# Expert stages of a two-block transformer kernel: PSUM bank of the gathered weights, and the order of two small steps around it

### What is the reference?

```python
def hier_moe(xn, w_group, b_group, w_expert, b_expert, w_gate, w_up, w_down):
    ...
    g_w, g_idx = lax.top_k(g_prob, 1)
    ...
    e_w, e_idx = lax.top_k(e_prob, TOPK_IN_GROUP)
    e_w = e_w / jnp.sum(e_w, axis=-1, keepdims=True)
    comb = g_w * e_w
    expert_id = g_idx * EXPERTS_PER_GROUP + e_idx
    cw = jnp.einsum('tk,tke->te', comb, jax.nn.one_hot(expert_id, N_EXPERTS, dtype=jnp.float32)).astype(xt.dtype)
    hid = jax.nn.silu(jnp.einsum('td,edf->tef', xt, w_gate)) * jnp.einsum('td,edf->tef', xt, w_up)
    y = jnp.einsum('tef,efd->td', hid * cw[:, :, None], w_down)
    return y.reshape(b, s, d)
```

### What does the change do?

On TensorE the bank for `cws` is now taken from banks 4 and 5 and those for the turned `GA` from banks 6 and 7, outside the rotation of eight. The weights are gathered right after the first pair's hidden rows are turned, and `GA` is turned after that. ScalarE copies the turned hidden rows before the turned `GA`. VectorE copies `CWS` ahead of its `take()` and no longer behind it.

```diff
                 def gather_weights():
-                    b = bank("cws", l, by=[("cws", l)])
+                    b = bank("cws", l, by=[("cws", l)], of=(4, 5))
...
                 def turn_gather():
                     for t in range(TT):
-                        b = bank("gt", l, t, by=[("gt", l, t)])
+                        b = bank("gt", l, t, by=[("gt", l, t)], of=(6, 7))
...
                 gather()
-                turn_gather()
                 turn_all()
                 gather_weights()
+                turn_gather()
                 down_all()
...
+                turn_hidden(0)
                 for t in range(TT):
                     e.wait_ge(*at("gtx", l, t))
                     e.activation(GT3[:, :, tok(t)], ps("gt", l, t)[:, 0:384].rearrange("p (a n) -> p a n", a=3), ACT.Copy,
                                  scale=1.0).then_inc(up("act", ("gt", l, t)))
-                turn_hidden(0)
                 take()
...
                 turn_hidden(0)
-                take()
                 e.wait_ge(*at("cwx", l))
                 e.tensor_copy(CWS[:, :, :], ps("cws", l)[:, 0:123].rearrange("p (a n) -> p a n", a=3)).then_inc(up("dve", ("cws", l)))
+                take()
                 beyond(l)
```

### Where does the old version spend its time?

The page is one execution under the profiler, slowest core; times in us unless marked ns, Lnnn a source line. Parts: engine busy times, 40 slices in busy tenths (PEclk is TensorE's granted clock), DMA queues, the critical chain, the costliest instruction groups (busy, mean ns, idle before and its releaser), DMA issues.

```text
span 1397.9 us, 15618 instructions
## 1 busy us (share of the span) xinstructions
PE 1283.3 (92%) x5907; PEld 1036.7 (74%) x5907; DVE 977.8 (70%) x1307; ACT 743.4 (53%) x1057; POOL 16.0 (1%) x35
## 2 busy tenths in 40 slices
PE   7989999899998888989999979998987889899996
PEld 5876677788887776778888768877766667788885
DVE  4567876698987778568989774677766396446564
ACT  6364545577776665347767664332334264444342
POOL 0000000000000000000000000000001000000000
PEclk9996999999999987999999999999998999999998
DMA  8430133499995412348999852577765543355530
GB/s 348 153 156 30 35 151 128 173 371 348 355 364 211 162 61 81 146 177 304 366 352 364 298 192 91 211 301 272 280 244 200 200 181 121 106 181 226 225 152 30
DMA packets 41162, 291.70 MB, mean 209 GB/s; under 512 B 4717, under 2 KB 5104, under 8 KB 6272
## 3 DMA queue, kind: packets, MB, share of 16 engines
q1 hardware_dynamic: 40176, 287.82, 53.9%
q0 software_dynamic: 768, 2.49, 0.6%
q10 hardware_dynamic: 144, 0.39, 0.1%
HBM read 289.64 MB, written 1.05 MB: 208 GB/s over the span
## 4 chain that ended last, share of the span: by engine, by line
PE 79%; DVE 13%; ACT 5%; issue 2%; DMA 0%; DVEq 0%; ACTq 0%; SPq 0%
PE ps L416 21%; PE ps L418 21%; PE ps L417 21%; DVE wl L1408 4%; ACT wh L1035 2%; PE ps L434 2%; PE ps L534 2%; DVE AR L1582 1%; ACT XN L1047 1%; PE ps L858 1%; PE ps L683 1%; PE ps L684 1%; PE ps L600 1%; PE ps L512 1%; PE ps L535 1%
## 5 line engine op out<-in xcount | busy, mean ns | idle before, releaser
L1408 DVE TENSOR_TENSOR wl<-ring,wh 128x2048 fp32r<-128x2048 f32 x232 | 529.1, 2289 | 168.5 <-ACT wh L1035 164.8
L1035 ACT ACTIVATE wh<-ring 128x2048 fp32r<-128x2048 f32 x232 | 441.3, 1913 | 106.5 <-PE ps L418 106.5
L416 PE MATMUL ps<-wh,XH 128*128 128x512 f32 x1040 | 416.7, 401 | 20.5 <-DVE wl L1408 13.1
L418 PE MATMUL ps<-wh,XL 128*128 128x512 f32 x1040 | 408.4, 393 | 0.0
L417 PE MATMUL ps<-wl,XH 128*128 128x512 f32 x1040 | 407.6, 392 | 0.0
L416 PEld LDWEIGHTS ps<-wh,XH 128*128 128x128 f32 x1040 | 196.9, 189 | 66.9 <-issue 16.1
L418 PEld LDWEIGHTS ps<-wh,XL 128*128 128x128 f32 x1040 | 196.7, 189 | 43.1
L417 PEld LDWEIGHTS ps<-wl,XH 128*128 128x128 f32 x1040 | 197.4, 190 | 37.9
L416 PE MATMUL ps<-wh,HT 128*128 128x512 f32 x360 | 146.2, 406 | 22.3 <-DVE wl L1408 8.6
L418 PE MATMUL ps<-wh,HT 128*128 128x512 f32 x360 | 143.5, 399 | 0.0
L417 PE MATMUL ps<-wl,HT 128*128 128x512 f32 x360 | 143.1, 397 | 0.0
(11 more groups left out here) (292 smaller groups left out, 1317.9 us busy)
## 6 DMA issues: line engine op xcount, KB each, us to landing
ring<-stream_dram SPq DMA_DIRECT2D x272, 1024.0 KB, 5.5
H<-x_dram SPq DMA_DIRECT2D x2, 512.0 KB, 5.4
out_dram<-XN SPq DMA_DIRECT2D x2, 512.0 KB, 2.7
XN<-ag_dram POOLq DMA_DIRECT2D x1, 768.0 KB, 4.5
AR<-pT_dram POOLq DMA_DIRECT2D x2, 256.0 KB, 2.8
AR<-g_final_dram POOLq DMA_DIRECT2D x1, 512.0 KB, 3.9
C<-cols_dram ACTq DMA_DIRECT2D x1, 385.0 KB, 5.1
ring<-stream_dram SPq DMA_DIRECT2D x2, 144.0 KB, 2.4
```

Source lines behind the costliest of these rows:

```text
L416: e.matmul(o, ah, bh, start=start, stop=False)
L418: return e.matmul(o, al, bh, start=False, stop=stop)
L1035: e.activation(wh[:, k % WBUF, :], ring[:, n % RING, :], ACT.Copy, scale=1.0).then_inc(up("whi", ("whi", k)))
L1408: e.tensor_tensor(wl[:, k % WBUF, :], ring[:, n % RING, :], h.bitcast(F32), ALU.subtract).then_inc(up("wlo", ("wlo", k)))
```

### What were the times without the change?

| what | value |
|---|---|
| median time | 1399.66 us |
| the profiled execution: its time, its span | 1399.89 us, 1397.9 us |
| TensorE matmul busy | 1283.3 us (92%) |
| VectorE busy | 977.8 us (70%) |
| ScalarE busy | 743.4 us (53%) |
| chain that ended last, by engine | PE 79%, DVE 13%, ACT 5%, issue 2% |
| layer 0: last gather matmul starts; six transposes of `GA` start; four of the hidden rows start | 247.70; 248.34; 249.00 us |
| layer 0: granted TensorE clock, 254.7 to 257 us and 260 to 263 us | 0.50 and 0.97 |
| layer 1: the same steps, with the first `down_all` matmul at | 622.51 us |

### What did the forecast say?

TensorE was taken to bound the expert stages, standing still for a VectorE copy behind a split. An earlier start (5.2 us) plus the kept clock (3.9 us) made 9.1 us, 1390.6 us; predicted 1391.0 us, range 1388.5 to 1396.0.

### Did it help?

The edit hardly moved the run time (-0.43%).

Measured beside each other, the changed kernel took 1394.76 us (median of 6 runs, 1390.52 to 1396.31) and the kernel before 1401.37 us (6 runs, 1397.87 to 1404.22). The ratio is 0.9957 with a 95% interval of 0.9936 to 0.9978: faster by 3 to 9 us, by 6 us as the best value. The same two programs timed again gave a ratio of 0.9973 (0.9958 to 0.9988).

A forecast was written before the change was run, and what follows sets the result against it.

The forecast's parts named there:

- The start of the down matmuls: Expert stages: down sums start near 252.2 and not 254.8, set by TensorE's own order; 2.6 us a layer, 5.2 us.
- The clock: Expert stages: with a gap of about 1 us the granted clock stays, giving 2.6 us (layer 0) and 1.3 us (layer 1).
- the clock falls anyway: Expert stages: the gap and the small matmuls, being light work, lower the clock; about 5 us of gain are left.
- The later split: Next chunk's split moves about 2.4 us later but ends near 257, its matmuls start near 260.5; costs nothing.
- The shifted rotation of banks: After each expert stage the rotation shifts by three banks; taken as neutral within 1 us.
- the way to a slower time: Later attention stages and gated layers: TensorE waits for banks still being read, near 1404 us; slower by over 0.3% 0.03.

### Why was the prediction right on the time and wrong on the clock?

Below, the mark is the start of the last pair of gather matmuls in an expert stage, and the down matmuls are the 24 that multiply the hidden rows of the first pair of experts by their down weights.

**The main cause.** The kernel got faster because TensorE no longer stands still in front of the first pair's down matmuls, for a copy of 0.28 us that stood behind a 2.29 us split on VectorE. The copy freed the PSUM bank that one of the down sums needed. Before, the first down matmul came 7.09 and 7.05 us after the mark (layer 0, layer 1), with a wait of 3.92 and 3.88 us for the copy; after the change it came at 4.46 and 4.67 us. That is 2.63 + 2.38 = 5.0 us of the 6 us (3 to 9) that the kernel gained. Two runs show that this wait made the difference: with only the copy moved ahead of the split and every bank as before, the distance was 3.85 and 3.81 us and the kernel took 1394.02 us against 1401.46 us; with everything as changed but the copy back behind the split, it was 4.46 us in both layers and the kernel took 1395.57 us against 1401.46 us. Either part is enough, and both together (1394.76 us against 1401.37 us) brought no more than one that these runs could tell.

**The start of the down matmuls: right.** The forecast said that TensorE's own order would then set the start, behind a shorter bank wait ahead of the gathered weights, 2.6 us earlier a layer, 5.2 us in all. It was 2.63 + 2.38 = 5.0 us. The wait ahead of the gathered weights was 1.25 us where the forecast had "about 1 us".

**The clock: the step that failed.** The forecast said that with a gap of only about 1 us the clock would stay up, and booked 2.6 and 1.3 us for it. It fell in both layers of the changed kernel's profile, to 0.50 (1.2 GHz). In layer 0 the 24 down matmuls took 7.17 us where they had taken 8.08, a gain of 0.9 us and not 2.6; in layer 1 it was 6.95 us against 6.96, a gain of nothing and not 1.3. The sum is then 5.0 + 0.9 = 5.9 us where 9.1 were forecast, and the measured ratio gives 6 us (3 to 9). That the two agree so closely is luck: a second profile of the changed kernel saved 7.6 us in the two stages. The forecast time was 1391.0 us, 1388.5 to 1396.0, and the 1394.76 us lie inside it, though the clock term failed, because the range had room for that: the forecast had said that about 5 us are left if the clock falls anyway. That case is what came.

The runs show this of the clock. After waits of 3.9 us (before, two layers) and of 2.37 us (an added wait, one layer) it fell each time. With the same 1.25 us wait (three profiles, six layers) it fell in four, layer 0 each time and layer 1 once, and held in two. With the copy alone moved ahead of the split, waits of 0.69 and 0.64 us, it held in both layers. With the wait filled by five 512-column matmuls it held in both layers, the down matmuls took 5.56 us, and the kernel took 1393.74 us beside 1396.45 us for the changed one (their intervals overlap); it held in one more layer that was filled in the same way. With other banks and no wait ahead of the gathered weights, but all the light work of 41 and 128 columns, it held in both layers too (5.56 and 5.52 us).

Together the clock fell in seven of nine layers with a wait of 1.25 us or more, and in none of seven with at most 0.69 us, and four of these seven had all the light matmuls and no filling. If the falls after the 1.25 us waits were chance alone, all four would lie in those six of the thirteen layers about one time in fifty. So the low clock follows the standing still, as far as 16 layers tell. Whether light matmuls help a wait of 1.25 us to bring it about wasn't tried, nor is it shown what decides between the fall and none: the same 1.25 us can pass unharmed or cost up to 1.6 us.

The Trainium skill, page "TensorE: Matmul & The Clock Gate", section "A second HAM failure mode: psum-queue depth-cycling", describes a kernel in which TensorE idles briefly between groups while it goes through PSUM banks, often enough that its clock goes down and up. The trace here agrees in kind, with one wait a layer and not one between all groups: a bank wait of 1.25 us came ahead of a fall in four layers of six.

**The later split: right.** The split that the copy used to stand behind was forecast to move later and end near 257 us, at no cost. It ended at 258.67 us in a profile in which the stage began 1.56 us later, and the matmuls that read it began near 263.6 us (12 of 0.23 us after 260.89).

**The shifted rotation of banks: right, as far as seen.** The change takes three banks out of the rotation in each expert stage, so later stages get other banks. The forecast took this as neutral within 1 us, and named as the way to a slower time that later stages would wait for banks still being read. From the first gate and up matmul of layer 1's gathered tokens to the end the kernel took 768.4 us before and 769.4 us after, and 767.6 us with the copy alone moved and the old rotation; five further profiles with a shifted rotation lie between 767.0 and 769.7 us. If there is a cost it is about 1 us.

**What stays open.** Timed a second time, the changed kernel was only 3.4 us faster than the kernel before (1.7 to 5.9 us by the interval), less than the 7.6 us that its profile of that time saved inside the two stages. Single executions scatter by more than that in stages that the change doesn't touch. The attention stage between the two expert stages is one: from the first gate and up matmul of layer 0's gathered tokens to layer 1's mark took 352.6 us before, 350.5 us after, and 359.9 us in the kernel with only the copy moved, at a lower granted clock. The windows of that stage, of the kernel before and then of the one with the copy moved (both reached layer 1's mark at about 615.5 us, so the windows end at the same work):

```profile
514.00:570.00 56.00, 49.20 (x259) 37.99 (x258) 43.16 (x83) 29.45 (x92) 0.00 (x0) 0.77 0.31 114
```

```profile
514.00:570.00 56.00, 54.73 (x235) 41.50 (x236) 40.34 (x75) 25.70 (x76) 0.00 (x0) 0.60 0.31 114
```

The mean granted clock there was 0.77 in one and 0.60 in the other. In the eight profiles the stretch took 349.8 to 359.9 us, and it was longest in the two kernels with the shortest expert stages: 359.9 us with the copy alone moved, and 358.5 us with the banks that leave no wait. In the latter the two stages took 9.26 and 9.23 us from the mark to the first gate and up matmul, where they had taken 15.17 and 14.01 us: 10.7 us less together. And yet its profiled execution took 1399.83 us, like that of the kernel before (1399.89 us). Of the four others one took 1399.66 us and three 1385.58 to 1387.27 us. So what a stage saves isn't always what the kernel saves. Whether a shorter expert stage moves the odds of the low clock behind it, or whether this was chance, isn't known from one or two profiles of each.

### What carries over to other kernels?

Where PSUM banks rotate, look up whose copy frees the bank that comes next and what stands ahead of that copy on its engine: a copy of 0.28 us behind a split of 2.29 us held TensorE for 3.9 us. Try the smaller edit first: moving the copy ahead of the split, one statement, gave all that two new bank lists and three changes of order gave (1394.02 and 1394.76 us, each against 1401.4 us).
When a wait is shortened and not removed, book the shortened wait, and the clock only with a chance; here 1.25 us of standing still brought the clock down in four layers of six, and 0.69 us or less in none of seven.

### What did the runs show of the hardware that was not expected?

A wait of 1.25 us on TensorE, after a dense stretch at full clock, was followed by half clock in four layers and by nothing in two (in two of the three profiled executions one layer fell and the other held): the 24 down matmuls of the first pair of experts took 7.17, 6.95, 7.14 and 7.15 us in four, and 5.55 us twice. Ten more 512-column matmuls whose results nobody reads, put into such a wait, made the two stages together 1.6 us shorter than the same kernel's without them (10.02 + 10.02 us against 11.61 + 10.01 us, from the last pair of gather matmuls to the first gate and up matmul of the next step), with the clock at 2.4 GHz throughout; in the other profile without them the stages took 11.63 + 11.62 us.
